# A hybrid encoder step on one Trainium2 core: four of the six key/value column chunks through seven half-sized products instead of eight

**Profiler page.** The page is one execution under the profiler, slowest core; times in us unless marked ns, Lnnn a source line. Parts: engine busy times, 40 slices in busy tenths (PEclk is TensorE's granted clock), DMA queues, the critical chain, the costliest instruction groups (busy, mean ns, idle before and its releaser), DMA issues.

```text
span 2197.5 us, 33780 instructions
## 1 busy us (share of the span) xinstructions
PE 2165.6 (99%) x12524; PEld 1859.8 (85%) x12524; DVE 1140.5 (52%) x1972; ACT 882.4 (40%) x1701; POOL 315.1 (14%) x466
## 2 busy tenths in 40 slices
PE   8999999999999999999999999999999999999998
PEld 7888888888888998888788888888888888988887
DVE  5758988988744453224422222255555554663223
ACT  4643333233455352223322222456565655542221
POOL 1622111211101000001100000113131322010000
PEclk9999999999999999999999999999999999999999
DMA  8734434534644334222433333444444445544224
GB/s 268 227 112 117 108 106 104 134 101 116 233 137 144 108 106 176 79 77 66 176 117 100 116 100 100 138 150 129 144 144 146 132 142 187 168 153 172 77 76 153
DMA packets 179558, 293.39 MB, mean 134 GB/s; under 512 B 25716, under 2 KB 105248, under 8 KB 176800
## 3 DMA queue, kind: packets, MB, share of 16 engines
q1 hardware_dynamic: 133872, 164.57, 24.6%
q0 software_dynamic: 24448, 87.68, 12.8%
q10 hardware_dynamic: 21168, 40.18, 5.4%
HBM read 243.09 MB, written 48.61 MB: 133 GB/s over the span
## 4 chain that ended last, share of the span: by engine, by line
PE 80%; DVE 11%; issue 3%; ACT 2%; DMA 2%; DVEq 0%; ACTq 0%; SPq 0%; POOL 0%
PE PS L1547 12%; PE PS L1549 12%; PE PS L1548 12%; PE PS L214 9%; PE PS L215 9%; PE PS L216 9%; DVE WL L196 2%; PE PS L1509 2%; PE PS L1511 2%; PE PS L1510 2%; PE PS L828 1%; DVE FA L659 1%; DVE FA L655 1%; DVE FA L650 1%; DVE FA L652 1%
## 5 line engine op out<-in xcount | busy, mean ns | idle before, releaser
L214 PE MATMUL PS<-XH,WH 128*128 128x512 f32 (+1 forms) x1408 | 522.7, 371 | 1.6 <-DVE EST L2294 1.6
L196 DVE SCALAR_TENSOR_TENSOR WL<-RAW,vec,WH 128x256 fp32r<-128x256 f32 (+1 forms) x608 | 281.4, 523 | 458.4 <-ACT WH L182 453.9
L215 PE MATMUL PS<-XL,WH 128*128 128x512 f32 (+1 forms) x1408 | 511.1, 363 | 0.0
L216 PE MATMUL PS<-XH,WL 128*128 128x512 f32 (+1 forms) x1408 | 510.5, 363 | 0.0
L1547 PE MATMUL PS<-WH,XH 128*128 128x512 f32 x1168 | 457.5, 392 | 6.8 <-DVE WL L196 4.4
L1548 PE MATMUL PS<-WL,XH 128*128 128x512 f32 x1168 | 455.2, 390 | 0.0
L1549 PE MATMUL PS<-WH,XL 128*128 128x512 f32 x1168 | 455.1, 390 | 0.0
L182 ACT ACTIVATE WH<-RAW,vec 128x256 fp32r<-128x256 f32 (+1 forms) x608 | 282.5, 535 | 337.3 <-DMA RAW<-in_w_kv_dram 172.1
L191 DVE TENSOR_TENSOR WL<-RAW,WH 128x1024 fp32r<-128x1024 f32 (+1 forms) x120 | 141.1, 1179 | 322.9 <-ACT WH L178 322.4
L216 PEld LDWEIGHTS PS<-XH,WL 128*128 128x128 f32 x1408 | 264.3, 188 | 38.0
L214 PEld LDWEIGHTS PS<-XH,WH 128*128 128x128 f32 x1408 | 264.9, 188 | 35.7 <-DVE EST L2294 2.2
(11 more groups left out here) (328 smaller groups left out, 2379.2 us busy)
## 6 DMA issues: line engine op xcount, KB each, us to landing
RAW<-in_w_in_a_dram SPq DMA_DIRECT2D x64, 512.0 KB, 4.2
RAW<-in_w_in_b_dram SPq DMA_DIRECT2D x64, 512.0 KB, 3.9
RAW<-in_w_kv_dram SPq DMA_DIRECT2D x48, 512.0 KB, 3.7
RAW<-in_w_out_a_dram SPq DMA_DIRECT2D x32, 512.0 KB, 3.8
RAW<-in_w_out_b_dram SPq DMA_DIRECT2D x32, 512.0 KB, 3.8
scratch_in_a<-EST ACTq DMA_DIRECT2D x32, 320.0 KB, 3.4
RAW<-in_w_glu_dram SPq DMA_DIRECT2D x24, 384.0 KB, 3.3
scratch_in_b<-EST ACTq DMA_DIRECT2D x26, 320.0 KB, 3.4
```

Of the source, the lines that this page charges most:

```text
L196: ins = eng.scalar_tensor_tensor(out=wview(WL, slot, ph)[:, kt, :], in0=wview(RAW, slot, ph)[:, kt, :], scalar=vec[:, g:g + 1], in1=wview( ...
L214: pe.matmul(acc, wh, xh, start=first, stop=False)
L215: pe.matmul(acc, wh, xl, start=False, stop=False)
L216: return pe.matmul(acc, wl, xh, start=False, stop=last)
```

**Old kernel.**

| what | value |
|---|---|
| time, median of 3 (lowest to highest) | 2198.77 us (2196.97 to 2201.66) |
| the profiled execution: its own time, its span | 2199.16 us, 2197.5 us |
| TensorE matmul busy | 2165.6 us, 99% of the span, x12524 |
| VectorE, ScalarE, GpSimd busy | 1140.5 us (52%), 882.4 us (40%), 315.1 us (14%) |
| DMA over the span | 293.39 MB, mean 134 GB/s |
| granted TensorE clock | 9 tenths or more in all 40 slices |

**Task.**

```python
def rms_norm(x, g):
    x32 = x.astype(jnp.float32)
    y = x32 * lax.rsqrt(jnp.mean(x32 * x32, axis=-1, keepdims=True) + EPS) * g.astype(jnp.float32)
    return y.astype(x.dtype)

def shared_kv(x, g_kv, w_kv):
    bsz, l, _ = x.shape
    kv = rms_norm(x, g_kv) @ w_kv
    k, v = jnp.split(kv, 2, axis=-1)
    return (k.reshape(bsz, l, SB_HEADS, SB_HEAD_DIM), v.reshape(bsz, l, SB_HEADS, SB_HEAD_DIM))

def trunk(x, mem_k, mem_v, ssm_h0, past_k, past_v, q_offset, p):
...
    for layer in range(DEPTH):
        if layer == N_A_LAYERS:
            k_new, v_new = shared_kv(x, p['g_kv'], p['w_kv'])
...
```

**Change tried.** A pair of kv chunks is now one stage "pairs", two of them for columns 1024 to 3071. For the prompt the 512 x 2048 activations and the 2048 x 1024 weights are cut into quarters (256 x 1024 and 1024 x 512), and seven products of quarters and of sums of quarters (Strassen's scheme in Winograd's form) take the place of eight. The weight sums T1 to T4 are made in the out_a stage: 16 pieces of 1 MB are loaded by GpSimd into the four residual buffers, scaled and summed by ScalarE and VectorE, and stored to a scratch tensor in DRAM. The activation sums are made in the second kv chunk. The sample block is multiplied as before, by the four quarters. Each pair has 32 weight units of 512 KB, where its two chunks had 16. Units are B11, B21, T2, T1, T3 (four each), B22 and B12 in turn (four each), T4 (four). The residual rows are loaded after the pieces; the steps that set up the stick-breaking attention wait for the end of the pairs.

```diff
+HALF_K = KT // 2
+PIECES_MOVED = 32 * 2 * HALF_K // NRES
+PAIR_COLS = ((2, 3), (4, 5))
+PAIR_UNITS = [(op, g) for op in ("B11", "B21", "T2", "T1", "T3") for g in range(4)]
+PAIR_UNITS += [(op, g) for g in range(4) for op in ("B22", "B12")] + [("T4", g) for g in range(4)]
+COMBINED = ("T2", "T1", "T4", "T3")
+COMBINE_AT = [2 + 3 * x // 2 for x in range(2 * HALF_K)]
...
-                ("kv", io["w_kv"], 2, RW, 16, 6, 8),
+                ("kv", io["w_kv"], 2, RW, 16, 2, 8),
+                ("pairs", io["w_kv"], 2, RW, 16, 2, len(PAIR_UNITS)),
...
+        PIECE = [RES[k][:].rearrange("p (j c) -> p j c", j=4) for k in range(NRES)]
+        SH = nc.alloc_sbuf_tensor_at("SH", [P, 4, HALF_K, 2 * P], F32R, offset=FA_AT)
+        SL = nc.alloc_sbuf_tensor_at("SL", [P, 4, HALF_K, 2 * P], F32R, offset=FA_AT + 16 * HALF_K * 2 * P)
+        SUM, = place([(4, HALF_K, 2 * P)], at=4 * HALF_K * 2 * P)
...
+            return {"B": (0, 1), "C": (2, 3), "D": (4, 5)} if pair == 0 else {"B": (2, 3), "C": (0, 1), "D": (4, 5)}
...
+            for k in range(NRES):
+                sp.wait_ge(s_resd[k], PIECES_MOVED)
+            for pair in range(2):
+                for k, (op, g) in enumerate(PAIR_UNITS):
+                    if op[0] == "T":
+                        src = combined(pair)[:, 2 * g:2 * g + 2, COMBINED.index(op), :]
+                    else:
+                        src = src_wide(ph.w, g + (0 if op[1] == "1" else HALF_K // 2), 2, PAIR_COLS[pair][int(op[2]) - 1] * RW, RW)
+                    load_unit(sp, ph, pair_unit(pair, k), k, src)
...
             for k in range(4, ph.upc):
                 kv_unit(k, None)
-            with pe.Fori(1, ph.chunks) as i:
-                for k in range(ph.upc):
-                    unit_moving(pe, ph, ph.upc * i + ph.first + k, k, i, NT)
+            for k in range(ph.upc):
+                unit_moving(pe, ph, ph.upc + ph.first + k, k, 1, NT)
+            def pair_products(pair):
...
+                left = {"B11": (XH, XL, 0, 0), "B21": (XH, XL, HALF_K, 0), "T4": (XH, XL, HALF_K, 2)}
+                left |= {op: (SH[:, j], SL[:, j], 0, 0) for op, j in (("T1", 0), ("T2", 1), ("T3", 2), ("B22", 3))}
+                into = {"B11": "B", "T2": "B", "T3": "B", "T4": "B", "T1": "C", "B21": "D", "B22": "D"}
+                for k, (op, g) in enumerate(PAIR_UNITS):
+                    U = pair_unit(pair, k)
...
+                    if op != "B12":
+                        xh, xl, k0, t0 = left[op]
+                        for i in range(2):
+                            if g == 0:
+                                ready(op, i)
+                            c = slice(P * (t0 + i), P * (t0 + i) + P)
+                            for kt in range(2):
+                                x = k0 + 2 * g + kt
+                                first = g == 0 and kt == 0 and op in ("B11", "T1", "B21", "B22")
+                                ins = three(pe, PS[:, banks[into[op]][i], :], xh[:, x, c], xl[:, x, c], wh[:, kt, :], wl[:, kt, :],
+                                            first, g == 3 and kt == 1, skip_group_check=True)
+                    if op[0] == "B":
+                        bank = 5 + int(op[2])
+                        if pair and g == 0 and op in ("B11", "B22"):
+                            pe.wait_ge(s_ev["kv"], 13 if op == "B11" else 18)
+                        for kt in range(2):
+                            x = 2 * g + kt + (0 if op[1] == "1" else HALF_K)
+                            ins = three(pe, PS[:, bank, :], XH[:, x, HEAD:TOK], XL[:, x, HEAD:TOK], wh[:, kt, :], wl[:, kt, :],
+                                        g == 0 and kt == 0 and op in ("B11", "B22"), g == 3 and kt == 1 and op in ("B21", "B12"))
+                    ins.then_inc(s_wu, 1)
...
+            for pair in range(2):
+                pair_products(pair)
             ph = phases["in_b"]
             for x in range(ph.upc):
-                unit_mixed(pe, ph, ph.first + x, x, 0, ready=(lambda b: pe.wait_ge(s_ev["kv"], 26 + b)) if x == 0 else None)
+                unit_mixed(pe, ph, ph.first + x, x, 0, ready=(lambda b: pe.wait_ge(s_ev["kv"], 27 + b) if b > 1 else pe.wait_ge(s_gm, M_C + 14)) if x == 0 else None)
             pe.wait_ge(s_ev["kv"], 30)
...
+            def scale_piece(x):
+                act.wait_ge(s_resd[x % NRES], 32 * (x // NRES) + 16)
+                g = phases["pairs"].gcol + x % HALF_K
+                act.activation(PIECE[x % NRES][:, 1, :], PIECE[x % NRES][:, 1, :], ACT.Copy, scale=vec[:, g:g + 1]).then_inc(s_gs, 1)
...
+            def set_high(j):
+                act.wait_ge(s_gm, M_S + j + 1)
+                act.activation(SH[:, j], SUM[:, j], ACT.Copy).then_inc(s_fh, 1)
...
+            def pair_copies(pair):
...
+                def store(stage, block, t):
+                    act.dma_start(pair_dst(pair, block, t), stage).then_inc(s_kvst[t], 16)
...
+                for k in range(ph.upc):
+                    ahead(split_high, act, ph, pair_unit(pair, k), k)
+                    if k == 4:
+                        done(3)
+                        for t in range(NT if pair == 0 else 2):
+                            act.wait_ge(s_kvst[t], st)
+                        for i in range(2):
+                            copy(ST1[:, i, :], banks["B"][i])
+                    elif k == 8:
+                        done(7)
+                        act.wait_ge(s_kvst[NT - 1], st)
+                        copy(STS[:, 0, :], 6)
+                    elif k == 9:
+                        act.wait_ge(s_ev["kv"], ev + 3)
+                        store(STS[:, 0, :], 0, NT - 1)
+                        act.wait_ge(s_gm, gm + 2)
+                        for i in range(2):
+                            store(ST1[:, i, :], 0, i)
+                    elif k == 12:
+                        done(11)
+                        for i in range(2):
+                            copy(ST2[:, i, :], banks["B"][i])
+                    elif k == 20:
+                        done(19)
+                        for i in range(2):
+                            act.wait_ge(s_kvst[2 + i], st)
+                            copy(ST3[:, i, :], banks["B"][i])
+                    elif k == 23:
+                        act.wait_ge(s_gm, gm + 6)
+                        for i in range(2):
+                            store(ST3[:, i, :], 1, 2 + i)
+                    elif k == 28:
+                        done(27)
+                        copy(STS[:, 1, :], 7)
+                    elif k == 29:
+                        act.wait_ge(s_ev["kv"], ev + 8)
+                        store(STS[:, 1, :], 1, NT - 1)
+                        act.wait_ge(s_gm, gm + 8)
+                        for i in range(2):
+                            store(ST2[:, i, :], 1, i)
+                done(ph.upc - 1)
+                for i in range(2):
+                    copy(ST4[:, i, :], banks["B"][i])
+                for i in range(2):
+                    act.wait_ge(s_ev["kv"], ev + 9 + i)
+                    store(ST4[:, i, :], 0, 2 + i)
...
             kv_chunk(0, "k", 0, begun=2)
-            with act.Fori(1, 3) as i:
-                kv_chunk(i, "k", i * RW)
-            with act.Fori(3, 5) as i:
-                kv_chunk(i, "v", i * RW - 3 * RW)
-            kv_chunk(5, "v", 2 * RW)
+            kv_chunk(1, "k", RW, then={4: 0, 5: 1, 6: 2, 7: 3})
+            for pair in range(2):
...
+            def combine_piece(x):
+                b11, b12, b21, b22 = (PIECE[x % NRES][:, j, :] for j in range(4))
+                g1 = phases["pairs"].gcol + x % HALF_K
+                g1, g2 = vec[:, g1:g1 + 1], vec[:, g1 + HALF_K:g1 + HALF_K + 1]
+                stt = dve.scalar_tensor_tensor
+                dve.wait_ge(s_gs, MIXB + x + 1)
+                mine(stt(out=b22, in0=b22, scalar=g2, in1=b12, op0=ALU.mult, op1=ALU.subtract))
+                mine(stt(out=b12, in0=b11, scalar=g1, in1=b12, op0=ALU.mult, op1=ALU.subtract))
+                mine.wait()
+                mine(stt(out=b11, in0=b11, scalar=g1, in1=b22, op0=ALU.mult, op1=ALU.add))
+                mine.wait()
+                stt(out=b21, in0=b21, scalar=g2, in1=b11, op0=ALU.mult, op1=ALU.subtract).then_inc(s_gm, 1)
...
                         ahead(split_low, dve, ph, ph.upc * n + ph.first + k, k)
+                        if l == 0 and ph.upc * n + k in COMBINE_AT:
...
                 ahead(split_low, dve, ph, ph.first + k, k)
-            with dve.Fori(1, 5) as i:
-                chunk(ph, i)
-            chunk(ph, 5)
+            def set_sum(j):
...
+                o = SUM[:, j]
+                if j == 0:
+                    dve.wait_ge(s_x1st, 80)
+                    mine(tt(o, high(1, 0), high(1, 1), ALU.add))
+                    mine.wait()
+                    mine(tt(o, o, low(1, 0), ALU.add))
+                    mine.wait()
+                    tt(o, o, low(1, 1), ALU.add).then_inc(s_gm, 1)
+                elif j == 1:
+                    dve.wait_ge(s_gm, M_S + 1)
```

(162 more changed lines are left out.)

45 lines of the change are left out of this document (34 added, 11 removed).

**Effect.** Run time went down by 0.73%.

| | before | after |
|---|---|---|
| median (lowest to highest), us | 2198.80 (2196.97 to 2201.66), 4 runs | 2183.01 (2181.02 to 2184.59), 4 runs |
| the profiled execution: its own time, its span | 2199.16, 2197.5 | 2181.02, 2179.2 |

The ratio is 0.9927, with a 95% interval of 0.9909 to 0.9944: the kernel is 15.8 us faster (12.3 to 20.0 us by the interval). The profiled execution after was the fastest of its four, so its span shows a difference of 18.3 us.

What follows compares the result with a forecast made beforehand. TensorE was taken to bound the kernel where the change acts. From 2198.8 us, less 21.7 for removed matmuls, plus 1 for the out-projection and 4 for the pairs, came 2182 us, range 2176 to 2193.

Steps and rivals of the forecast that it cites:

- 96 matmuls at 0.226 us, 21.7 us: Pairs of kv chunks: 432 matmuls instead of 480 per pair, so two pairs save 96, 21.7 us.
- Stalls in the pairs for want of weights: Pairs: tight weight feed adds stalls of a few tenths of a us on some ten units; 2 to 6 us with copies.
- The model behind it: Pairs: load 3.7 us, ScalarE 2 x 0.717, VectorE 2 x 0.749, 6.6 us before hops; time available 6.8 to 8.1 us.
- Out-projection, 0 to 2 us for moving and summing the pieces: out_a: VectorE 48 us and ScalarE 11 us more, 32 MB more moved, mostly beside the chain; loss 0 to 2 us.
- Activation sums that fit "barely" into a chunk of 54 us: Activation sums: fourteen operations of about 3 us each stretch over a chunk of 54 us and barely fit.
- The slower end: Pairs: weight traffic about 190 GB/s, loads 6 us, 64 units stall; with out_a delays 38 us, about 2215 us; slower 0.06.

**Why the prediction was right.**

The changed kernel took 2183.01 us where 2182 was forecast, in a range of 2176 to 2193. The main cause of the faster kernel is the one named: TensorE, which in the key/value projection pauses only in three waits at its start (4.4 us in the kernel before) and is busy without a break after them, issues 96 matmuls of 128x512 less (12428 instead of 12524), and each is worth 0.2265 us. With exactly 96 such matmuls put back into the pairs of the changed kernel that stage took 21.8 us longer (220.1 against 198.3 us) and the kernel 2208.24 us, above the 2197.84 us of the kernel before. (That is 25.2 us above the changed kernel; the rest lies in waits and reduced clock in other stages of that run, not in the pairs.)

Point by point:

- **96 matmuls at 0.226 us, 21.7 us.** Right: 21.8 us when they were put back. The Trainium skill, page "TensorE: Matmul & The Clock Gate", section "Back-to-back issue gap", has N / 2.4 + 2.5 ns for an isolated matmul at full clock, which would be 215.8 ns for N = 512 (an estimate from that page), and a smaller figure for a pipelined stream. The trace here does not agree: 226.5 ns, with a weight load before each and 4-byte operands. The measurement decides.
- **Stalls in the pairs for want of weights, 2 to 6 us, a few tenths of a us on some ten units around B22 and B12.** Right in place, too high in size. The pairs missed 864 x 0.2267 us by 2.4 us. About 0.9 of it is no stall but a 1% longer spacing in the products of sums, which was not foreseen; some 1.5 us are left as stalls. In the B22, B12 and T4 units the excess was 1.5 us, and with the B12 units lengthened from 6 to 18 matmuls it fell to 0.24 us, B22's share of that spacing. The model behind it, that a unit needs about 6.6 us from the use of the unit four back, held as a direction and not as a number: with the four B12 units of a pair in a row, instead of in turn with B22, it gave some 4 to 5 us more, and the pairs took 9.4 us more, 2.5 of them in one unit behind the pauses, at a granted clock of 0.67.
- **Out-projection, 0 to 2 us for moving and summing the pieces.** The mechanism was not foreseen, the size a little over the range on average, and up to 4.3 us. VectorE's 64 operations took 0.75 us each, 48 us, exactly as added up. The pieces as a whole cost some 2 to 3 us: without them the kernel took 2179.95 us (ratio 0.9917 against 0.9927). What cost was most likely not the work but the order: the residual rows, which used to be loaded 27 us into the stage, now come in one burst of 4 MB behind the last pieces and fill the DMA engines (409 GB/s from 998 to 1008 us, share 1.01). A weight load that took 3.8 us took 10.7 to 11.9. With all the pieces moved and summed, and only these four loads issued one behind the other, the kernel took 2180.10 us, and the weight loads behind them 6.9 us at most. In three of four traced executions with this out-projection TensorE then ran dry for 1.0 to 2.0 us in the last chunk, and the stage took 2.1 to 4.3 us longer; without the pieces it took 231.2 us, as before the change.
- **Activation sums that fit "barely" into a chunk of 54 us.** Too careful: an operation took 2.3 us and not 3, fourteen of them 32 us, and TensorE did not pause there (busy for all of 70.00 us from 1093 to 1163 us).
- **The slower end, weight traffic of 190 GB/s in the pairs and so loads of 6 us.** The traffic came, 199 GB/s, but not the slow loads: the median load in the pairs was 4.0 us, at most 6.4.

The sum for the changed kernel: 21.7 us, less 2.4 in the pairs, less 2.1 on average in the out-projection, is 17.2 us. The measured 15.8 us has an interval of 12.3 to 20.0, which holds it; the last 1.4 us are not told apart from noise; a stretch at reduced clock at the start of the key/value stage, which costs 1.6 us in five of eight traced executions and is told below, would be of that size if it had struck the changed kernel more often. That the forecast hit within about 1 us is partly luck: 1 us had been put down for the out-projection, which lost 2.1, and 4 for the pairs, which lost 2.4, and the two errors partly cancel.

Three things stay open: whether the loads issued one behind the other really remove the pause in the out-projection (2180.10 us against 2183.01, with overlapping intervals and one traced execution); why the same burst in the kernel before, with no pieces (2197.48 us against 2198.1), made no pause, for want of the pieces' traffic or because the weight load came later behind it; and why the B12 units in a row pause from the second one on.

**What to carry to other kernels.**

Where an engine is busy without a pause, the gain of removing work from it is a count times the spacing in a stretch without pauses, and it can be forecast to within a few us; the doubt lies in what the new arrangement does to the feed, so compute for the shortest units how long a buffer has between its release and its next use. When buffers are lent to other data, look at what their owner did with them: a load that moves from a quiet time into a burst ahead of a deadline can cost more than the extra work itself. And trace more than one execution before calling a stage unchanged, for the one trace of the changed kernel was the only one of four with this out-projection that showed no loss in it.

**What the runs showed of the hardware.**

**A short pause can be followed by a stretch at half clock.** TensorE's clock has two levels, 2.4 and 1.2 GHz, and the granted clock of a window is a mean over them. In all eight traced executions TensorE had the same three waits of 4.2 to 4.6 us in all (the longest 2.3 to 2.7) at the start of the key/value stage, in code common to all. From 1040 to 1080 us the granted clock was 1.00 with 187 matmuls in three of them and 0.96 with 179 to 181 in five. The changed kernel, and then the kernel before with late residual rows:

```profile
1040.00:1080.00 40.00, 35.52 (x187) 29.50 (x186) 24.81 (x33) 18.47 (x32) 3.59 (x6) 1.00 0.30 98
```

```profile
1040.00:1080.00 40.00, 35.80 (x180) 29.55 (x179) 22.98 (x32) 18.39 (x33) 3.58 (x6) 0.96 0.28 93
```

Seven matmuls are 1.6 us, which the pause costs on top of itself in some executions and not in others. A single wait did it too: after the one of 2.0 us at 1013 us in the out-projection, told above with the 96 matmuls put back, 0.83 was granted over 10 us; after waits of 1.8 and 1.0 us at the same place in two other runs the clock stayed at 1.00. The page "TensorE: Matmul & The Clock Gate" of the Trainium skill, section "What's actually happening", says that a hardware monitor sets the clock by how busy TensorE has been, between two levels, half and full. The trace agrees with that rule: the mean of 0.96 came behind pauses only, though not behind all of them.

**DMA at its limit.** From 1003 to 1008 us the changed kernel moved 421 GB/s at a DMA share of 1.02, the most in any 5 us read here. The Trainium skill, page "DMA: Bandwidth & Descriptors", section "Where 436 GB/s comes from", puts the ceiling at 435 GB/s on the SBUF side, and at about 358 GB/s for traffic with HBM, half of what one stack of that memory gives to its two cores. This stretch, residual rows read from HBM by a kernel on one core, stayed under the first figure and went above the second.

```profile
1003.00:1008.00 5.00, 5.00 (x23) 4.14 (x23) 0.00 (x0) 0.00 (x0) 0.00 (x0) 1.00 1.02 421
```

**Matmuls with the sums as stationary operand are 1% slower.** Timeline of the changed kernel, a T2 unit with SH and SL as stationary operand, from one unit's first matmul to the next's (12 matmuls, 2.75 us, 0.229 us each):

```profile
1199.10 0.39 PE L231 MATMUL PS<-WH,SH 128*128 128x512 f32 x1
...
1201.85 0.39 PE L231 MATMUL PS<-WH,SH 128*128 128x512 f32 x1
```

and a T4 unit, whose moving weights are sums too, but whose stationary operand is XH or XL (10 matmuls, 2.27 us, 0.227 us each):

```profile
1251.73 0.39 PE L232 MATMUL PS<-WL,XH 128*128 128x512 f32 x1
...
1254.00 0.39 PE L233 MATMUL PS<-WH,XL 128*128 128x512 f32 x1
```

With no pause at all in them, T1, T2, T3 and B22 units were each some 0.02 us or more too long in all six traces of kernels with pairs, 0.9 us over the two pairs, even in the run that had hardly any other excess. The longer spacing goes with the tile of the stationary operand; why was not tested.
